# First norm of a decoder step: the first weight unit in column thirds between the transposes, splits in quarters, one x tile loaded alone

**Profile.** One profiled execution on the slowest core, in us unless ns is written; L12 is line 12 of the kernel. 1 busy time (PEld: TensorE's weight loads), 2 busy tenths in 40 slices (PEclk: granted clock), 3 DMA queues, 4 the chain that ended last, 5 costly groups with the idle time before them and its releaser, 6 DMA issues.

```text
span 2768.7 us, 43058 instructions
## 1 busy us (share of the span) xinstructions
PE 2490.2 (90%) x16835; PEld 2197.0 (79%) x16835; DVE 1341.5 (48%) x2739; ACT 686.5 (25%) x1187; POOL 751.9 (27%) x582
## 2 busy tenths in 40 slices
PE   3978999995989998989978884999999999999996
PEld 2968888995878887867756663999889889898884
DVE  6036999998367776223354446234331222312227
ACT  3025211110334554212243333111301101011111
POOL 5221222232120100234411110235434434334343
PEclk9979999998999999999988995999999999999998
DMA  5132231221422210155544435240111110111101
GB/s 207 48 101 68 79 115 70 92 92 47 114 73 67 59 36 25 58 196 206 205 166 139 149 117 181 97 158 23 46 46 46 45 44 31 45 45 45 45 30 65
DMA packets 147817, 244.08 MB, mean 88 GB/s; under 512 B 42530, under 2 KB 115395, under 8 KB 138307
## 3 DMA queue, kind: packets, MB, share of 16 engines
q1 hardware_dynamic: 114050, 178.85, 19.8%
q0 software_dynamic: 9216, 33.56, 3.5%
q10 hardware_dynamic: 24384, 29.40, 3.0%
HBM read 180.01 MB, written 59.08 MB: 86 GB/s over the span
## 4 chain that ended last, share of the span: by engine, by line
PE 66%; DVE 21%; ACT 3%; DMA 3%; issue 3%; DVEq 2%; SPq 1%; POOL 1%; POOLq 0%; ACTq 0%; PEldq 0%
DVE masks L1860 7%; PE ps L1373 5%; PE ps L1374 5%; PE ps L1372 5%; PE ps L1353 4%; PE ps L1352 4%; PE ps L1354 4%; DVE maskS L1860 3%; PE ps L912 3%; PE ps L913 3%; PE ps L1039 3%; PE ps L914 3%; PE ps L1021 2%; PE ps L829 2%; PE ps L830 2%
## 5 line engine op out<-in xcount | busy, mean ns | idle before, releaser
L427 POOL TENSOR_TENSOR pool_go<-pool_go 128x1 f32<-128x1 f32 x73 | 16.8, 230 | 1652.6 <-PE ps L914 638.6
L2296 DVE TENSOR_TENSOR res<-res,ps 128x512 f32<-128x512 f32 (+1 forms) x270 | 184.8, 687 | 516.5 <-PE ps L1374 516.5
L432 POOL TENSOR_TENSOR w_lo<-raw,w_hi 128x512 fp32r<-128x512 f32 x292 | 383.9, 1346 | 21.6 <-issue 11.8
L912 PE MATMUL ps<-xt_hi,w_hi 128*128 128x368 f32 x768 | 260.5, 339 | 4.3 <-ACT kT L1462 4.2
L913 PE MATMUL ps<-xt_lo,w_hi 128*128 128x368 f32 x768 | 255.9, 333 | 0.0
L914 PE MATMUL ps<-xt_hi,w_lo 128*128 128x368 f32 x768 | 255.1, 332 | 0.0
L1353 PE MATMUL ps<-m_lo,w_hi 128*128 128x368 f32 x720 | 237.7, 330 | 0.0
L1354 PE MATMUL ps<-m_hi,w_lo 128*128 128x368 f32 x720 | 237.2, 329 | 0.0
L1352 PE MATMUL ps<-m_hi,w_hi 128*128 128x368 f32 x720 | 237.2, 329 | 0.0
L1372 PE MATMUL ps<-w_hi,a_hi 128*128 128x512 f32 (+1 forms) x576 | 227.0, 394 | 8.6 <-DVE res L2296 8.6
L1374 PE MATMUL ps<-w_lo,a_hi 128*128 128x512 f32 (+1 forms) x576 | 227.0, 394 | 0.0
(11 more groups left out here) (332 smaller groups left out, 5878.4 us busy)
## 6 DMA issues: line engine op xcount, KB each, us to landing
raw<-w_stream SPq DMA_DIRECT2D x73, 1024.0 KB, 4.9
qT_d<-kT ACTq DMA_DIRECT2D x48, 184.0 KB, 1.9
gate_d<-kT ACTq DMA_DIRECT2D x48, 184.0 KB, 1.9
gst<-gate_d SPq DMA_DIRECT2D x16, 552.0 KB, 4.9
gvog_d<-kT ACTq DMA_DIRECT2D x64, 128.0 KB, 1.9
qraw<-qT_d SPq DMA_DIRECT2D x64, 128.0 KB, 2.9
part_d<-gst SPq DMA_DIRECT2D x8, 552.0 KB, 3.4
pst<-part_d SPq DMA_DIRECT2D x8, 552.0 KB, 6.2
```

Source lines behind the costliest of these rows:

```text
L432: last = pool.tensor_tensor(w_lo[:, s, part], raw[:, s, part], w_hi[:, s, part].bitcast(F32), ALU.subtract)
L912: pe.matmul(out, hi, xt_hi[:, k, cols], start=k == 0, stop=False)
```

**Old kernel.**

| | before |
|---|---|
| median of 3 runs | 2764.67 us (2763.7 to 2772.04) |
| span of the profiled execution (no time of its own is listed for it) | 2768.7 us |
| PE busy | 2490.2 us, 90% |
| DVE busy | 1341.5 us, 48% |
| POOL busy | 751.9 us, 27% |
| ACT busy | 686.5 us, 25% |
| mean granted TensorE clock | 0.958 |

**Reference program.**

```python
def reference(x_prompt, x_sample, cache_k, ..., w_in, ..., w_ff_down, ln2_g, ln2_b):
    meta = jnp.broadcast_to(meta_tokens[None], (B, N_META, D))
    hp = layer_norm(jnp.concatenate([meta, x_prompt], axis=1), ln_in_g, ln_in_b)   # 1040 rows of 1024
    hs = layer_norm(x_sample, ln_in_g, ln_in_b)                                    # 64 rows
    ...
        mix_p, (kp, vp, kip, sp) = token_mixer(hp, *mix_w, ...)     # begins with h @ w_in
        hp = post_norm_block(hp, mix_p, *ffn_w)
        ...

def layer_norm(x, g, b):
    mu = jnp.mean(x, -1, keepdims=True)
    var = jnp.mean(jnp.square(x - mu), -1, keepdims=True)
    return (x - mu) * lax.rsqrt(var + LN_EPS) * g + b
```

**Patch.** x tile 2 is loaded by a transfer of its own ahead of the gain and bias, tiles 3 and 4 behind them. GpSimd splits the first two units by quarters, one behind each bias add. The transposes use two PSUM slots (banks 6 and 7, 4 and 5) in place of four. TensorE computes unit 0 as six pieces of 24 matmuls, (half, third), three of them between transposes and three behind the last; it no longer waits at barrier 1 but reports to it behind unit 0. SyncE passes the barrier before it loads units 2 and 3.

```diff
@@ gpsimd
-            shift(0, h_sb, lb, range(4))
-            split(0, 16, None)
-            shift(0, h_sb, lb, range(4, NT))
+            def split_quarter(s, c):
+                if c == 0:
+                    pool.wait_ge(raw_in[s], 16)
+                part = slice(512 * c, 512 * c + 512)
+                pool.tensor_copy(w_hi[:, s, part], raw[:, s, part])
+                pool.drain()
+                last = pool.tensor_tensor(w_lo[:, s, part], raw[:, s, part], w_hi[:, s, part].bitcast(F32), ALU.subtract)
+                if c == 3:
+                    last.then_inc(w_split, 1)
+            for t in range(NT):
+                shift(0, h_sb, lb, [t])
+                if t < 8:
+                    split_quarter(t // 4, t % 4)
             pool.wait_ge(n_h, NT)
-            split(1, 16, None)
             split_units(2, U_PA - 1)
@@ sync
             load_x(1, 2, 1)
+            load_x(2, 3, 5)
...
-            load_x(2, 5, 2)
+            load_x(3, 5, 2)
...
             sp.wait_ge(ln_in, 48)
+            barrier(sp, 1)
             load_units(2, 4)
-            barrier(sp, 1)
@@ tensor
+            def first_unit(c, n, tiles):
+                pe.wait_ge(lo_ok, tiles)
+                out = ps[:, 3 * c + n, 0:N3]
+                cols = slice(N3 * n, N3 * n + N3)
+                for k in range(KC):
+                    at0 = (KC * c + k) * P
+                    hi, lo = w_hi[:, 0, at0:at0 + P], w_lo[:, 0, at0:at0 + P]
+                    pe.matmul(out, hi, xt_hi[:, k, cols], start=k == 0, stop=False)
+                    pe.matmul(out, hi, xt_lo[:, k, cols], start=False, stop=False)
+                    last = pe.matmul(out, lo, xt_hi[:, k, cols], start=False, stop=k == KC - 1)
+                if n == 2:
+                    last.then_inc(unit_done if c else half_done, 1)
...
                 pe.wait_ge(n_h, t + 1)
-                if t >= 4:
-                    pe.wait_ge(lo_ok, t - 3)
-                transpose_tile(h_sb[:, t, :], rows_of(t), 2 * (t % 4), tr_ok)
-            pe.wait_ge(lo_ok, NT)
-            barrier(pe, 1)
-            for u in range(4):
+                if t >= 2:
+                    pe.wait_ge(lo_ok, t - 1)
+                transpose_tile(h_sb[:, t, :], rows_of(t), 6 - 2 * (t % 2), tr_ok)
+                if t == 4:
+                    pe.wait_ge(w_split, 1)
+                    first_unit(0, 0, 3)
+                if t == 5:
+                    first_unit(1, 0, 3)
+                if t == 7:
+                    first_unit(0, 1, 6)
+            first_unit(1, 1, 8)
+            first_unit(0, 2, NT)
+            first_unit(1, 2, NT)
+            pe.drain().then_inc(stage, 1)
+            for u in range(1, 4):
                 unit_f(u % 2, u + 1, [2 * u + c - 1 if 2 * u + c >= 2 else None for c in range(2)])
```

More of the change, by code:

```diff
@@ L317, in build @@
         ln_in = sem("ln_in")
-        x_in = [sem(f"x_in{i}") for i in range(5)]
+        x_in = [sem(f"x_in{i}") for i in range(6)]
         n_var, n_std, n_shift, n_z, n_g, n_h = (
@@ L1412, in norm @@
                         act.wait_ge(transposed, u + 1)
-                        src = flat[:, 1024 * (u % 4):1024 * (u % 4) + 1024].rearrange("p (k n) -> p k n", n=P)
+                        src = flat[:, 1024 * (3 - u % 2):1024 * (3 - u % 2) + 1024].rearrange("p (k n) -> p k n", n=P)
                         act.activation(xt_hi[:, :, P * u:P * u + r], src[:, :, :r], ACT.Copy).then_inc(ok, 1)
@@ L1755, in norm @@
                         dve.wait_ge(hi, u + 1)
-                        lo_part(slice(P * u, P * u + rows_of(u)), u % 4, lo)
+                        lo_part(slice(P * u, P * u + rows_of(u)), 3 - u % 2, lo)
             def lo_part(cols, slot, ok, x_hi=xt_hi, x_lo=xt_lo):
@@ L1765, in x_landed @@
             def x_landed(t):
-                dve.wait_ge(x_in[(0, 1, 2, 2, 2, 3, 3, 3, 4)[t]], 16)
+                dve.wait_ge(x_in[(0, 1, 5, 2, 2, 3, 3, 3, 4)[t]], 16)
                 if t == 2:
```

**Predicted.** The kernel was taken as bound by the first norm, then by TensorE. Unit 1 was to start near 73.3 instead of 89.2, about 16 us less; taking 15.7 us off gave 2749 us, range 2743 to 2758 us.

**Outcome.** New time over old: 0.9946, so faster.

| | before | after |
|---|---|---|
| median (six runs each) | 2764.34 us (2761.83 to 2772.04) | 2750.26 us (2741.71 to 2758.86) |
| ratio to before, 95% interval | | 0.9946 [0.9931, 0.9962] |
| span of the profiled execution | 2768.7 us | 2747.5 us |
| PE busy | 2490.2 us, 90% | 2480.2 us, 90% |
| POOL busy | 751.9 us, 27% | 760.5 us, 28% |

The account below looks back on a forecast made before the run.

Parts of the forecast that it names:

- Unit 0 behind tile 8: Behind tile 8's transpose: three pieces left, 12.1 us, unit 0 ends near 72; unit 1 waits some 1.2 us, starts near 73.3.
- Tile 2 alone: First norm's loads: tile 2 loaded alone, with 2.5 MB asked for and not 4, should land about 3 us sooner.
- GpSimd's rounds: First norm: quarter 2.3 us plus bias add 2.35, 4.7 per tile, fits under VectorE's 5.5; w_split near 33, tile 8 near 60.
- TensorE's pace: Unit 0 on TensorE: three of six pieces run before tile 8 is transposed, one of them at the slow pace.
- The other side: Unit 0 all slow (44 us), two slots hold up the norm: unit 1 near 91, about 2767 us; slower by over 0.3%: 0.03.

**Why the prediction came out.**

**The time and the main cause.** 2749 us was forecast, with 2743 to 2758 as the range; 2750.26 us was measured, 14.1 us less than before by medians. The main cause is that three of the six pieces of unit 0 run in TensorE's idle time between the transposes. With all six put back behind the last transpose, and the rest of the change kept, the kernel took 2761.04 us, 0.9991 [0.9975, 1.0007] of before, and unit 1 started at 86.92 us in place of 75.14. So the pieces bring 11.8 us. The tile loaded alone brings 2.3 us: with tile 2 loaded beside tiles 3 and 4 again, unit 1 started at 77.48. The two make 14.1 us, the lead that the traces show at the end of unit 1 (before 113.75, after 99.67); that they add up so closely is in part chance, as tile 2's start differs by 0.5 us between two traces with the same loads. The early tile would then account for about all of the 2.3 us that are left without the pieces; no run left out both. The pieces can run there because TensorE no longer waits for the barrier. That they need unit 0's quarters is not shown: before, its split, made whole, was done at 38.83, and the first piece now starts at 39.38.

**Unit 0 behind tile 8: right, 1.8 us late.** Three pieces of 24 matmuls at 0.168 us, 12.1 us, were forecast behind tile 8's transpose, and an eviction that unit 1 waits for, 1.2 us. Measured: tile 8 transposed at 60.99, unit 0's last matmul issued near 73.5, a wait of 1.32 us, unit 1 at 75.14 where 73.3 was forecast.

**Tile 2 alone: the size was off.** About 3 us was forecast from the bytes asked for, 2.5 MB in place of 4; the loads in the trace before (three of x of 512, 512 and 1536 KB, gain and bias of 512 KB each) make 3.5 MB. The statistics of tile 2 started at 10.85 for 12.77, 1.9 us sooner. The tile no longer ended the wait: the small page table, the last of the three constants on the same semaphore, did. Undoing the load cost 2.3 us at unit 1.

**GpSimd's rounds: the step that failed.** The prediction put a bias add and a quarter at 4.7 us, with nothing for a wait between the two engines, and concluded that they fit under VectorE's 5.5 us per tile. Measured was 5.26 us per round, with no idle time between the first bias add at 14.29 and the last, which ends at 58.7. GpSimd, not VectorE, set when tile 8 came, and the first unit's split was ready at 35.4 where 33 was forecast. Nor does VectorE take 5.5 us for every tile. Its gain multiplies of tiles 0 and 8 in the kernel before:

```profile
14.85 1.22 DVE L1752 TENSOR_TENSOR h_sb<-h_sb,lg 128x1024 f32<-128x1024 f32 x1
...
51.33 1.28 DVE L1752 TENSOR_TENSOR h_sb<-h_sb,lg 80x1024 f32<-80x1024 f32 x1
```

They start 36.48 us apart, 4.56 us per tile; the last two tiles follow faster, 3.8 and 3.4 us apart, when VectorE has no more statistics to take, and then GpSimd is behind. With the second unit split whole behind the norm, tile 8's bias add ended at 53.9, unit 1 started at 69.50, and the kernel took 2746.12 us, 0.9929 [0.9906, 0.9952] of before. That the estimate for tile 8, near 60, lay near the measured 60.99 was luck: VectorE had been put too slow and GpSimd too fast. So it is in part luck, too, that the whole time came within 1.3 us of the forecast.

The missing half microsecond is part of a wait between the two engines. In one round of the changed kernel VectorE's gain multiply, alone 1.22 us, took 3.28 us beside GpSimd's bias add, and then GpSimd's cast took 1.61 us beside the multiply. With the multiply cut to 8 of 1024 columns the cast took 0.61 us, a round 4.28, and unit 1 started at 66.39. The Trainium skill, "SBUF — State Buffer", section "Who interferes with whom", says that a VectorE instruction with two SBUF inputs contends with a GpSimd instruction that reads SBUF, that the port they share is locked for one of them at a time, and that the order of issue decides which of them waits. The trace agrees: the multiply, issued at 19.70 beside the bias add (19.55 to 21.90), ended at 22.98, 1.08 us after that add; the cast, issued at 21.85 beside the multiply, ended at 23.46, 0.48 us after it. All eight multiplies that met GpSimd in this norm ended 1.07 to 1.09 us after the GpSimd operation beside which they were issued, though their own lengths read 1.24 to 3.28 us.

**TensorE's pace.** The forecast had one piece at the slow pace. The first piece began with 0.307 us per matmul and reached 0.167 us within it. But the third piece, which stands between the transposes of tiles 7 and 8, turned slow again after two matmuls, when TensorE had waited 3.82 us before it for GpSimd's bias add of tile 7. The timeline of the changed kernel, TensorE:

```profile
54.49 1.09 PE L869 MATMUL ps<-ident,h_sb 128*128 128x128 f32 x8 [3.82 <-POOL h_sb L441]
...
57.28 0.51 PE L883 MATMUL ps<-xt_lo,w_hi 128*128 128x368 f32 x1
57.59 0.51 PE L884 MATMUL ps<-xt_hi,w_lo 128*128 128x368 f32 x1
...
59.66 0.33 PE L883 MATMUL ps<-xt_lo,w_hi 128*128 128x368 f32 x1
59.82 0.33 PE L884 MATMUL ps<-xt_hi,w_lo 128*128 128x368 f32 x1
```

The busy time of the engines by stretch, for the changed kernel, shows the granted clock in its last columns, ahead of the share of the DMA engines and GB/s:

```profile
core 0: us, PE busy (x) PEld busy (x) DVE busy (x) ACT busy (x) POOL busy (x), PEclk, DMA share, GB/s
42.00:50.00 8.00, 8.00 (x53) 7.93 (x53) 7.02 (x11) 4.51 (x5) 7.71 (x6) 1.00 0.30 119
50.00:54.40 4.40, 0.67 (x7) 0.43 (x4) 3.36 (x3) 1.02 (x1) 4.40 (x3) 1.00 0.06 25
54.40:59.00 4.60, 4.51 (x21) 4.51 (x22) 1.23 (x1) 1.02 (x1) 4.19 (x4) 0.65 0.28 114
```

From 54.4 to 59 the clock is granted at 0.65 on average (0.50, the 1.2 GHz level, from 56.0 to 58.8), after 4.4 us in which TensorE was busy for 0.67. About eleven matmuls started 0.307 us apart in place of 0.167: 11 x 0.14 = 1.5 us, an estimate from these rows. It lies on the path: tile 8's bias add ended at 58.7, but the third piece issued its last matmul at 60.82, and only then came tile 8's transpose, at 60.99. With the second unit split behind the norm the third piece kept 0.167 us throughout, at a granted clock of 1.00, so a part of those 5.6 us is the clock's.

**The other side.** The slow pace through all of unit 0 and unit 1 near 91 did not come: the second piece and the last three ran at 0.167 us. Nor did the two transpose slots hold up the norm: with both slots and all pieces kept, and only the second unit's split moved, tile 8's bias add ended at 53.9, where it ended at 55.0 before the change.

**What to carry to other kernels.**

Work for an engine that idles in a prologue is worth what can be placed ahead of the last arrival: here half of a 24 us unit gave 11.8 us, while the rest of the change without it left the time within noise of before. When helper work is slipped between the steps of a chain, count it with the waits that it causes on its neighbour, and look whether the helper still has idle time; if it has none it sets the pace, and only what the pieces need should stand there (with unit 1's split moved behind the norm, unit 1 started 5.6 us earlier). Look for a multiply of two SBUF operands on VectorE beside such work: cut to 8 columns, which leaves out the gain, it let unit 1 start 8.8 us earlier. Judge a change of some microseconds in a run of 2.75 ms at a mark soon behind it in the trace, for spans differ by as much later on.

**What was not expected of the hardware.**

- Which of GpSimd's three operations is long depends on where VectorE's multiply falls. The cast took 1.61 us in most rounds; in the round at 40.64 the multiply was issued beside the cast, and the subtraction behind it was the long one:

```profile
42.97 0.62 POOL L453 CAST w_hi<-raw 128x512 fp32r<-128x512 f32 x1
43.04 1.63 DVE L1787 TENSOR_TENSOR h_sb<-h_sb,lg 128x1024 f32<-128x1024 f32 x1
43.73 2.08 POOL L455 TENSOR_TENSOR w_lo<-raw,w_hi 128x512 fp32r<-128x512 f32 x1
```

  Later it was issued beside the subtraction of 49.88, at 50.32, and the bias add of 51.11 took 3.33 us. The rounds hardly moved, 5.1 to 5.3 us. The Trainium skill, "Perfetto Trace Analysis", section "GPSIMD Engine Instruction", advises to time GpSimd by the spacing of starts and not by single durations; here the spacing is indeed the steadier of the two.
- The wait does not go by the size of the operation that waits: 8 columns of gain took 1.35 us where a bias add had as much left to run, 0.29 us where a subtraction had 0.27 us left, and 0.16 us with GpSimd idle.
- Before the change, TensorE ran its first 16 matmuls of unit 0 0.307 us apart, the pace that the matmuls of 56.0 to 58.8 in the changed kernel have at a granted clock of 0.50, the 1.2 GHz level, while the granted clock of that stretch (62.8 to 67.5) reads 1.00. So it is with the first piece of the changed kernel (39.3 to 42.0, granted 1.00). At the start of this run the pace of the matmuls says what the granted clock does not; later, from 54.4 to 59 in the changed kernel, the two agree.
